# A two-model transformer kernel on one core: the order of work in the FFN heads, the attention layers, the gated units and the gates' sums

### What is the reference?

```python
u = causal_dwconv(h @ w_up, conv_w, conv_b)
gate, up = split(u, 2)
x = x + (silu(gate) * up) @ w_down
```

### Which lines change?

1. FFN, SyncE: the two halves of a chunk are no longer issued together. Part 0 of chunk c now stands ahead of part 1 of chunk c - 1 in the queue (`lag=True`).
2. FFN head, TensorE: `stat_row` moves into `up(2)`, behind its first 9 products.
3. FFN head, ScalarE: the high copies of part 0 of chunks 4 and 5 (counted from the FFN's first) stand one place earlier, each behind the `tap` of tile 1 and 2. VectorE: the low split of chunk 5 stands ahead of `scaled(3)`.
4. Layers, VectorE: `latent_heads` ahead of `heads_part`; each low split of `LAYER_SPLITS` one step later than its high copy.
5. Gated units, TensorE: `fade(2)` is issued ahead of the loop, and `fade(u+3)` behind the scores of unit u, in place of `fade(u+2)` ahead of them. VectorE: the low split of a weight chunk moves from behind pair 4 to behind pair 2, and what follows the units waits for the last scores; only its second half waits for the last values.
6. Gates' sums, TensorE: from quarter 2 of chunk 7 to quarter 3; the turning of queries and keys stays in quarter 2.

The title given with the change also names a half k-tile behind the values; the diff has no line for it.

```diff
@@ SyncE
+                if lag:
+                    def next_first(c, slot, i):
+                        first_half(c, slot, i)
+                        second_half(c - 1, 1 - slot, i - 1)
+                    first_half(c0, c0 % 2, at_chunk)
+                    for i in range(1, 5):
+                        next_first(c0 + i, (c0 + i) % 2, at_chunk + i)
...
-                stream(c0 + 1, NFT - 1, 3072, ffn_b_d, n * (NFT - 1))
+                stream(c0 + 1, NFT - 1, 3072, ffn_b_d, n * (NFT - 1), lag=True)
@@ TensorE
                             for k in range(KT):
+                                if middle and (j, k) == (0, 3):
+                                    middle()
...
-                stat_row(k_left)
-                up(2, 0, 6)
+                up(2, 0, 6, lambda: stat_row(k_left))
...
+            fade(2)
             for u in range(len(UNITS)):
...
-                if 2 <= u + 2 < len(UNITS):
-                    fade(u + 2)
-                for n, (of, _) in enumerate(UNIT_PAIRS):
-                    if of == u:
-                        unit_scores(n)
-                        if n:
-                            unit_values(n - 1)
+                mine = [n for n, (of, _) in enumerate(UNIT_PAIRS) if of == u]
+                unit_scores(mine[0])
+                if u + 3 < len(UNITS):
+                    fade(u + 3)
+                for n in mine:
+                    if n:
+                        unit_values(n - 1)
@@ ScalarE, ffn
-                    if not isinstance(i, int) or i + 2 < NFT:
+                    if not isinstance(i, int) or 3 < i < NFT - 2:
                         up_part(i + (c0 + 2), slot)
...
                     tap(i, i)
+                    if i:
+                        up_part(c0 + 4, 0)
                     silu(i, i)
                     high(i, i)
-                up_part(c0 + 4, 0)
                 tap(2, 0)
+                up_part(c0 + 5, 1)
@@ VectorE
-                    if not isinstance(i, int) or i + 2 < NFT:
+                    if not isinstance(i, int) or 3 < i < NFT - 2:
                         split_part(i + (c0 + 2), slot, 3072, 0, n)
...
+                split_part(c0 + 5, 1, 3072, 0)
                 one(3)
...
-                if n == 4:
+                if n == 2:
                     split_now(C_K + 1)
...
-            dve.wait_ge(m["pe_o"], 9)
+            dve.wait_ge(m["pe_sc"], len(UNIT_PAIRS))
...
             for t in range(TT):
+                if t:
+                    dve.wait_ge(m["pe_o"], 9)
                 s(dve.tensor_tensor(nmT[t], nT[:, t], bc(K["levels"][:, 5].unsqueeze(1), 4, P), ALU.mult))
...
-                    if i in LAYER_SPLITS:
-                        c, part = LAYER_SPLITS[i]
+                    if i - 1 in LAYER_SPLITS:
+                        c, part = LAYER_SPLITS[i - 1]
                         split_part(wo + c, c % 2, chunk_size(wo + c), part)
...
                     if i == 4:
+                        latent_heads()
                         heads_part(YDQ, 16, 5, "dve_hd")
-                        latent_heads()
                         best_of("heads")
```

More of the change, by code:

```diff
@@ L397, in mixers_tables, with stream @@
                 sp.dma_start(pos_i[:], pos_d).then_inc(ld_tab, 16)
-            def stream(c0, n, size, src, at_chunk=0, first_there=0, only_first=False):
+            def stream(c0, n, size, src, at_chunk=0, first_there=0, only_first=False, lag=False):
                 at, a = base_of(size), cut(size)
@@ L428, in stream @@
                     return
+                if lag:
[5 more added lines that the diff above has]
+                        next_first(c0 + i, (c0 + i) % 2, at_chunk + i)
+                    with sp.Fori(0, (n - 5) // 2) as j:
+                        for s in range(2):
+                            next_first(2 * j + (c0 + 5 + s), (c0 + 5 + s) % 2, 2 * j + (at_chunk + 5 + s))
+                    for i in range(5 + (n - 5) // 2 * 2, n):
+                        next_first(c0 + i, (c0 + i) % 2, at_chunk + i)
+                    second_half(c0 + n - 1, (c0 + n - 1) % 2, at_chunk + n - 1)
+                    return
                 head = min(2, n)
@@ L951, in win_within @@
                 if (i, quarter_) == (7, 2):
+                    pe.wait_ge(m["pool_rope"], 1)
+                    for side, c in enumerate((ZRQ, ZRK)):
+                        for j in range(2):
+                            for t in range(TT):
+                                ins = pe.transpose(ps[:, 4 + side, (2 * j + t) * P:(2 * j + t + 1) * P],
+                                                   z[:, t, c + j * P:c + (j + 1) * P], ident)
+                        ins.then_inc(m["pe_qkA"], 1)
+                if (i, quarter_) == (7, 3):
                     pe.wait_ge(m["dve_g"], 1)
@@ L963, in win_within @@
                     ins.then_inc(m["pe_tail"], 1)
[L964 to L970, removed]
                 if (i, quarter_) == (8, 1):
```

### Where does the old version spend its time?

One profiled execution on the slowest core, in us unless ns is written; L12 is line 12 of the kernel. 1 busy time (PEld: TensorE's weight loads), 2 busy tenths in 40 slices (PEclk: granted clock), 3 DMA queues, 4 the chain that ended last, 5 costly groups with the idle time before them and its releaser, 6 DMA issues.

```text
span 1248.9 us, 23017 instructions
## 1 busy us (share of the span) xinstructions
PE 1170.4 (94%) x8942; PEld 1110.7 (89%) x8942; DVE 880.2 (70%) x1540; ACT 660.4 (53%) x1008; POOL 84.8 (7%) x79
## 2 busy tenths in 40 slices
PE   6999889999989999999998999999999989999996
PEld 6998788888989899998986899999998868899996
DVE  5775665366647887778686678877776766788776
ACT  5773123135536565557555556655565556465553
POOL 0064331020001000000000010000000000000000
PEclk9999579899999999999999999999999999999998
DMA  9542101254334555536322345555462223455541
GB/s 361 169 134 68 35 16 36 67 166 139 135 121 160 198 203 199 202 134 226 124 77 70 125 157 202 201 200 197 152 232 90 65 72 136 153 202 201 202 168 50
DMA packets 37680, 182.40 MB, mean 146 GB/s; under 512 B 4320, under 2 KB 4592, under 8 KB 29296
## 3 DMA queue, kind: packets, MB, share of 16 engines
q1 hardware_dynamic: 36896, 178.63, 40.8%
q0 software_dynamic: 720, 2.88, 0.7%
HBM read 180.45 MB, written 1.05 MB: 145 GB/s over the span
## 4 chain that ended last, share of the span: by engine, by line
PE 61%; issue 17%; DVE 14%; ACT 5%; DMA 2%; POOL 1%; SPq 0%; DVEq 0%; POOLq 0%; ACTq 0%
PE ps L645 16%; PE ps L647 15%; PE ps L646 15%; DVE w_lo L1991 4%; ACT w_hi L1472 2%; ACT arena L1795 1%; DVE arena L2611 1%; PE ps L1056 1%; PE ps L1309 1%; DMA raw<-in_ffn_b 1%; PE ps L1157 1%; PE ps L1168 1%; POOL stat L1866 1%; PE ps L1167 1%; ACT arena L1802 1%
## 5 line engine op out<-in xcount | busy, mean ns | idle before, releaser
L1991 DVE TENSOR_TENSOR w_lo<-raw,w_hi 128x1024 fp32r<-128x1024 f32 (+4 forms) x243 | 383.6, 1587 | 109.5 <-ACT w_hi L1472 109.1
L645 PE MATMUL ps<-hT_hi,w_hi 128*128 128x256 f32 x1408 | 399.5, 284 | 16.5 <-DVE w_lo L1991 9.7
L646 PE MATMUL ps<-hT_lo,w_hi 128*128 128x256 f32 x1408 | 394.8, 280 | 0.0
L647 PE MATMUL ps<-hT_hi,w_lo 128*128 128x256 f32 x1408 | 394.6, 280 | 0.0
L1472 ACT ACTIVATE w_hi<-raw 128x1024 fp32r<-128x1024 f32 (+4 forms) x243 | 324.9, 1345 | 111.2 <-PE ps L647 102.0
L645 PEld LDWEIGHTS ps<-hT_hi,w_hi 128*128 128x128 f32 x1408 | 269.8, 192 | 22.5 <-issue 10.6
L646 PEld LDWEIGHTS ps<-hT_lo,w_hi 128*128 128x128 f32 x1408 | 269.2, 191 | 0.0
L647 PEld LDWEIGHTS ps<-hT_hi,w_lo 128*128 128x128 f32 x1408 | 268.8, 191 | 0.0
L645 PE MATMUL ps<-w_hi,hT_hi 128*128 128x378 f32 (+2 forms) x448 | 159.1, 355 | 15.3 <-DVE w_lo L1991 12.1
L645 PE MATMUL ps<-a_hi,w_hi 128*128 128x256 f32 x560 | 156.2, 279 | 1.4 <-DVE a_lo L2124 1.4
L646 PE MATMUL ps<-a_lo,w_hi 128*128 128x256 f32 x560 | 154.9, 277 | 0.0
(11 more groups left out here) (344 smaller groups left out, 1341.1 us busy)
## 6 DMA issues: line engine op xcount, KB each, us to landing
raw<-in_ffn_b SPq DMA_DIRECT2D x63, 1024.0 KB, 5.6
raw<-in_ffn_b SPq DMA_DIRECT2D x63, 512.0 KB, 3.6
raw<-in_win SPq DMA_DIRECT2D x32, 756.0 KB, 4.6
raw<-in_win SPq DMA_DIRECT2D x20, 776.0 KB, 6.2
raw<-in_wo SPq DMA_DIRECT2D x24, 512.0 KB, 3.8
raw<-in_wk SPq DMA_DIRECT2D x8, 512.0 KB, 3.8
raw<-in_wv SPq DMA_DIRECT2D x8, 512.0 KB, 4.5
raw<-in_wout SPq DMA_DIRECT2D x8, 512.0 KB, 4.6
```

Source lines behind the costliest of these rows:

```text
L645: pe.matmul(out, a_hi_, b_hi, start=start, stop=False)
L646: pe.matmul(out, a_hi_, b_lo, start=False, stop=False)
L647: return pe.matmul(out, a_lo_, b_hi, start=False, stop=stop)
L1991: dve.tensor_tensor(w_lo[:, slot, lo:hi], raw[:, slot, lo:hi], w_hi[:, slot, lo:hi].bitcast(F32), ALU.subtract).then_inc(lo_done[part], 1)
```

### How long did it take before?

| | us |
|---|---|
| median of 3 runs | 1257.04 (1255.41 to 1259.9) |
| the profiled execution's own time | 1250.69 |
| its span | 1248.9 |
| TensorE busy | 1170.4 (94%) |
| VectorE busy | 880.2 (70%) |
| ScalarE busy | 660.4 (53%) |
| GpSimd busy | 84.8 (7%) |

### What did the forecast say?

TensorE, busy 94% of the span, bounds the kernel, so only its idle or half-clock time can be won. Layers 17.8, gated units 4.3, gates' sums 1.0 and FFN heads 1.0 sum to 24.1 us: 1257.04 to 1233 us, range 1222 to 1246.

### Did it help?

The edit saved 1.6% of the run time.

| | before | after |
|---|---|---|
| median of 4 runs each, us | 1257.11 (1255.41 to 1259.9) | 1235.66 (1231.22 to 1241.56) |
| the profiled execution's own time | 1250.69 | 1241.56 |
| its span | 1248.9 | 1239.8 |

The ratio is 0.984, with an interval of 0.980 to 0.988: the change makes the kernel 1.6% faster, 21.5 us by the medians, where 24.1 were forecast (1233, in a range of 1222 to 1246). The profiled execution of before is faster than all its timed runs, that of after is the slowest of its kernel, so the two traces are only 9 us apart. The trace of after must therefore show something that not every execution has, and it does, twice.

The account below looks back on a forecast made before the run.

Parts of the forecast that it names:

- Layers: Both layers' attention parts: latent heads earlier and low splits later, 2.7 and 6.2 us a layer, 17.8 us for two.
- Latent heads first: Layers: turning starts 2.26 us earlier, plus 0.4 of a clock fall; 2.7 us a layer, bounds 1.5 and 3.9.
- Splits a step on: Attention steps: VectorE's waits for high copies go, TensorE becomes the limit; 6.2 us a layer, bounds 3.1 and 7.2.
- the 1.5 that was to show it: Attention steps: sign that TensorE idles below 1.5 us of the steps' 65, which become 59.
- The rival that half of it would move to VectorE's even steps: Attention steps: idle time could move there, 2 x 3.1 us less gain, total 1240; chance 0.17.
- Gated units: Gated units: 1.1 from the earlier fade, 1.8 and 0.9 from the split, 0.5 behind; 4.3 us, bounds 2 and 11.
- the claim that the moved split fills idle time of VectorE: Gated units: the 2.3 us low split behind pair 2 fits VectorE's idle time, removing TensorE's 1.79 us idle.
- the full clock among the rivals: Gated units: clock stays full, VectorE limits at 3.6 us a unit; 7 us more gain, total 1226; chance 0.15.
- The lock that the prediction priced: Gated units: GpSimd's part falling on all four `faded` costs VectorE 3.8 us, total 1237; chance 0.04.
- Gates' sums: Gates' sums: TensorE's 1.17 us wait for VectorE filled by the turning; taken as 1.0 us, bounds 0 and 1.2.
- FFN heads: FFN heads: stalls move, `up(6)` 1.0 us earlier, 0.3 a head after clock falls; 1.0 for three, bounds -3 and +2.5.
- The rival by which VectorE's pace costs the steady FFN: Steady FFN: VectorE's 7.70 us a tile would have to exceed TensorE's 8.16; at 8.7, 1262 us; chance 0.03.

Follow-up runs that it names:

- experiment 2: Kernel before with the latent heads ahead of the dense heads alone, ratio 0.997; kernel before with the layers' low splits a step later alone, ratio 0.990.
- experiment 4: Kernel before with the gates' sums later, alone; ratio 1.002 (0.999 to 1.006).
- experiments 1, 5 and 6: Kernel before with layers' edits alone, 1237.81 us; with FFN edits alone, ratio 1.001; changed kernel without FFN edits, 1233.76 us; changed kernel again, 1228.18 us.

### Why was the prediction right?

**Layers, 17.8 forecast, 16.2 found** in the two traces (16.5 by the median of the layers alone; 17.1 between the means of the six profiles with both edits and the six with neither). *Latent heads first*, 2.7 a layer: the steps start 3.05 us earlier in both layers of after. Of this only 1.4 us is the wait itself. In the second layer, the steps begin 61.2 us behind the norm's sums in all seven profiles with the exchange. Of the seven without it, they begin at 62.6 in the two in which the clock held at the wait of 2.32 us, and at 64.1 to 64.3 in the five in which it fell; over both layers it fell in 10 of 14. The sum had 2.26 for the wait and 0.4 for the fall, the first too much and the second too little, so that 2.7 is near what was found by luck. In the first layer of five of those seven the clock fell earlier, behind another wait of 1.95 us, and took 1.5 us of it. *Splits a step on*, 6.2 a layer: the steps take 5.15 us less than in the trace of before; and over the 12 layers with the old code, whose mean is 57.7, 6.1 less. TensorE's idle time is 1.27 us, under the 1.5 that was to show it. The two halves may not be as independent as the sum had them: in the one profile of the exchange alone the clock fell in the steps of both layers and took most of its gain back (experiment 2). As it fell in 5 of 12 layers without the exchange too, that the second half is needed for the first is not shown. The rival that half of it would move to VectorE's even steps is refuted in all 14 layers.

**Gated units, 4.3 forecast.** 2.9 in the trace of after, 4.8 in three other executions with the edits (42.8 us against 47.5), and some 7 against the executions of the old units whose clock fell a wait earlier (49.5 to 50.2 us), a part of the gain that the sum lacked. The first values came 2.04 us earlier, 2.1 forecast. The step that failed is the claim that the moved split fills idle time of VectorE: in these traces that holds only where the clock is at half by then. I had put the full clock among the rivals as a gain of 7 us, with VectorE at 3.6 us a unit. When it came, it brought a stall of 6.57 us: 2.60 us of it the split, 1.60 `faded` at 2.55 in place of 0.95, and the rest the pick. The clock fell in it, and the sum was a loss of 1.8 against the other case.

The lock that the prediction priced is part of this. By the rows VectorE's and GpSimd's multiplications of one unit hardly overlap: GpSimd ran from 132.44 to 134.27, and VectorE's, which takes 0.95, ended at 135.08, 0.81 behind it; three us earlier VectorE was first and GpSimd's took 0.67 longer. The rule of the Trainium skill, "SBUF — State Buffer", section "SBUF: two separate sides", says that these exclude each other for the whole instruction. The trace agrees to within 0.14 us, by which the second ended sooner than 0.95 behind the first. Who pays depends on who comes first. VectorE paid in one unit of this execution, 1.6 us, and in none of the other executions with the edits, not in four.

**Gates' sums, 1.0 forecast.** 0.7 to 1.5 at the start of the decays, 1.2 in the mean, against executions whose clock held. The term lacked a part: in five of eight profiles without the edit the clock fell behind this wait of 1.5 us from start to start, for 3.7 us more. The trace of before was one of the three where it held, so nothing in it showed this. Nor does the median of this edit alone show any gain (experiment 4).

**FFN heads, 1.0 forecast, nothing measurable found.** A wait ahead of `down(1)`, about 2 us forecast, 1.0 to 1.9 found, start to start, in the heads of after; ahead of `up(6)` 2.4 forecast, 2.5 to 2.8 found. Both in place of those before `up(4)` and `up(5)`. In the first head `up(6)` starts 50.18 us behind the FFN's first product (423.37 - 373.19), before 51.62 (428.74 - 377.12): 1.4 earlier. The clock falls there in all three heads of after, and in 8 of 12 heads of the four profiles with these edits, where I took four in ten; with the old heads it fell in 8 of 24. So the chance of a fall was the term that was too small, and most of the 1.4 us goes back. The rival by which VectorE's pace costs the steady FFN didn't come: TensorE waits for nobody there.

**What wasn't foreseen** is the distance between products. It cost the profiled execution of after some 11 us in two FFNs and before's none, which is most of the difference between a gain of 9 us by the two traces and one of 21 by the medians. Had I had only the two traces I would have laid it to the FFN edits, since it appeared with them; experiments 1, 5 and 6 show that it comes without them and stays away with them. What draws it, and whether the edits change how often, stays open.

### What carries over to other kernels?

Where an engine waits for a copy that its producer makes last in a step, using it one step later was free here, where the consumer had a step of slack; it gained TensorE's idle time, and the falls of the clock that came with it in some executions. A filler that is moved into an engine's idle time may be hidden only at the clock at which that idle time was measured, so check it at both levels. Read one stall in several executions before pricing the clock behind it. Two traces are two draws: when they differ in a part that the edit can't touch, take a second profile of the same kernel before giving the difference a cause.

### What did the runs show of the hardware?

- Products of 128 x 256 in an unbroken series at full clock start 0.1133 or 0.1178 us apart (276 or 281 ns each in the groups), with nobody waiting. It can change at the start of a series, and almost never does within one (2 of 391).
- Behind the same wait the clock (from 1.00 to 0.50) fell in some executions and not in others: behind one of 1.5 us, start to start, ahead of small products in five of eight, and at the idle time of 2.32 us ahead of the latent turning in 10 of 14 layers. In the gated units of the changed kernel it fell 2.5 us behind a wait of 1.8 us in one execution, and in the other only 10 us later, in the next long wait.
- The runs of the same program scatter over 17 to 22 us (1226.18 to 1242.97 for the changed kernel, 1243.59 to 1265.97 for the kernel before). Falls and draws of this kind, of 1.5 to 6 us each, are what the profiled executions show of it; the others weren't profiled.
- When VectorE's 128x768 multiplication of two SBUF tiles starts 0.13 us ahead of GpSimd's, GpSimd's takes 2.50 us in place of 1.83; when GpSimd's starts 0.09 us ahead, VectorE's takes 2.55 in place of 0.95.
